# Sample states of an mLSTM layer taken in pairs, with split float32r updates and the normalizer as a 97th row

**Profile.** The page is one execution under the profiler, slowest core; times in us unless marked ns, Lnnn a source line. Parts: engine busy times, 40 slices in busy tenths (PEclk is TensorE's granted clock), DMA queues, the critical chain, the costliest instruction groups (busy, mean ns, idle before and its releaser), DMA issues.

```text
span 2571.0 us, 42256 instructions
## 1 busy us (share of the span) xinstructions
PE 2438.3 (95%) x17979; PEld 2299.7 (89%) x17979; DVE 1749.5 (68%) x2239; ACT 1007.5 (39%) x1423; POOL 100.6 (4%) x205
## 2 busy tenths in 40 slices
PE   6999999999889799999999999999998889999998
PEld 6999999999756489999999999999985569999998
DVE  6878778783345448787786487787854635877866
ACT  5524334543122435343344353333435634433422
POOL 1000000000011200000000100000001010000000
PEclk9999999999888899999999899999998989999999
DMA  5232322222122221332323322322332142232332
GB/s 183 64 105 91 91 83 80 68 71 83 48 76 63 80 66 56 109 91 76 97 66 99 121 83 68 113 66 89 106 119 78 40 141 66 91 90 83 90 92 70
DMA packets 292368, 221.97 MB, mean 86 GB/s; under 512 B 14666, under 2 KB 284258, under 8 KB 292181
## 3 DMA queue, kind: packets, MB, share of 16 engines
q1 hardware_dynamic: 283028, 185.84, 24.2%
q0 software_dynamic: 9152, 33.43, 3.9%
HBM read 206.78 MB, written 12.45 MB: 85 GB/s over the span
## 4 chain that ended last, share of the span: by engine, by line
PE 65%; DVE 23%; DMA 4%; issue 4%; ACT 3%; SPq 1%; DVEq 0%; ACTq 0%
PE psum L1320 21%; PE psum L1256 12%; PE psum L634 10%; DVE wlo L1089 6%; PE psum L659 6%; DMA raw<-in_w_ffn_up 4%; DVE raw L1108 1%; DVE raw L1106 1%; PE psum L2693 1%; DVE mixed L1425 1%; PE psum L672 1%; PE psum L1940 1%; PE psum L1242 1%; DVE raw L1103 1%; DVE hs_lo L1429 1%
## 5 line engine op out<-in xcount | busy, mean ns | idle before, releaser
L1084 ACT ACTIVATE whi<-raw 128x1024 fp32r<-128x1024 f32 (+2 forms) x424 | 409.1, 974 | 719.8 <-PE psum L1320 336.8
L1089 DVE TENSOR_TENSOR wlo<-raw,whi 128x1024 fp32r<-128x1024 f32 (+2 forms) x424 | 473.8, 1119 | 159.0 <-ACT whi L1084 158.5
L1256 PE MATMUL psum<-act_hi,whi 128*128 128x288 f32 x1040 | 307.5, 296 | 5.0 <-DVE wlo L1089 4.8
L1256 PE MATMUL psum<-act_lo,whi 128*128 128x288 f32 x1040 | 306.0, 294 | 0.0
L1256 PE MATMUL psum<-act_hi,wlo 128*128 128x288 f32 x1040 | 305.9, 294 | 0.0
L1320 PE MATMUL psum<-hs_hi,whi 128*128 128x288 f32 x1408 | 302.7, 296 | 2.0 <-DVE hs_lo L1429 1.8
L1320 PE MATMUL psum<-hs_lo,whi 128*128 128x288 f32 x1408 | 302.0, 295 | 0.0
L1320 PE MATMUL psum<-hs_hi,wlo 128*128 128x288 f32 x1408 | 302.0, 295 | 0.0
L1256 PE MATMUL psum<-bx_hi,whi 128*128 128x288 f32 x960 | 286.4, 298 | 6.9 <-DVE mixed L1422 3.5
L1256 PE MATMUL psum<-bx_hi,wlo 128*128 128x288 f32 x960 | 284.2, 296 | 0.0
L1256 PE MATMUL psum<-bx_lo,whi 128*128 128x288 f32 x960 | 280.5, 292 | 0.0
(11 more groups left out here) (472 smaller groups left out, 4712.8 us busy)
## 6 DMA issues: line engine op xcount, KB each, us to landing
raw<-in_w_ffn_up SPq DMA_DIRECT2D x352, 256.0 KB, 3.6
raw<-in_w_ffn_down SPq DMA_DIRECT2D x96, 384.0 KB, 3.1
raw<-in_w_ffn_down SPq DMA_DIRECT2D x32, 256.0 KB, 2.7
raw<-in_w_out SPq DMA_DIRECT2D x16, 512.0 KB, 4.4
raw<-in_w_in_a SPq DMA_DIRECT2D x14, 512.0 KB, 4.8
raw<-in_w_in_a SPq DMA_DIRECT2D x16, 384.0 KB, 3.9
raw<-in_w_kv SPq DMA_DIRECT2D x12, 512.0 KB, 4.1
vpg<-in_cache_v POOLq DMA_DIRECT2D x16, 384.0 KB, 4.2
```

The lines of the kernel that those rows point to most:

```text
L1084: act.activation(hi_slots[W.slot[v]][:, 0:n], raw_q[quarter][:, 0:n], ACT.Copy).then_inc(S.part_hi, 1)
L1089: dve.tensor_tensor(lo_slots[W.slot[v]][:, 0:n], raw_q[quarter][:, 0:n], hi_slots[W.slot[v]][:, 0:n].bitcast(F32), ALU.subtract).then_inc( ...
L1256: last = pe.matmul(psum[:, bank + s, 0:HALF], w[:, k, s, :], a[name][:, k, :], start=(k == 0 and step == 0), stop=(k == QD - 1 and step == 2))
```

**Old kernel.**

| what | value |
|---|---|
| time, median of 3 runs | 2587.69 us (2587.37 to 2594.58) |
| the profiled execution's own time | 2572.59 us |
| span of the profiled execution | 2571.0 us |
| PE, busy | 2438.3 us (95%) |
| VectorE, busy | 1749.5 us (68%) |
| ScalarE, busy | 1007.5 us (39%) |
| mean granted TensorE clock | 0.973 of full speed |
| chain that ended last, by engine | PE 65%, VectorE 23%, DMA 4%, issue 4%, ScalarE 3% |

**Task.**

```python
cq = jnp.einsum('bhed,bthd->bthe', C, q) * w_inter.transpose(0, 2, 1)[..., None]
num = jnp.einsum('bhts,bshd->bthd', w, v) + cq
den = jnp.sum(w, axis=-1) + w_inter * jnp.einsum('bhd,bthd->bht', n, q)
den = jnp.maximum(jnp.abs(den), jnp.exp(-m_t)).transpose(0, 2, 1)[..., None]
h = num / den
...
C_new = decay[..., None, None] * C + jnp.einsum('bhs,bshe,bshd->bhed', w_end, v, k)
n_new = decay[..., None] * n + jnp.einsum('bhs,bshd->bhd', w_end, k)
...
hA = (rms_norm(hA, g_h) * o).reshape(B, L, D_MAIN).astype(h.dtype)
```

**Patch.**

- Samples are taken two at a time, in the order 0, 5, 1, 6, 2, 7, 3, 4. Both old states are turned into two PSUM banks, and ScalarE copies each with its normalizer in one operation.
- The products with the queries use 32 columns of TensorE for each sample of a pair, side by side; the first pair's products and the second pair's turning stand ahead of the prompt's new state.
- The updates use float32r and 32 rows for each sample: eight tokens stand four times among the rows, as high times high, high times low, low times high, and zero. `v_rows` (by 32 small loads, once), `k_thrice` (by ScalarE, per head) and the masks in `stack` and `w_rows` make these rows.
- The normalizer is row 96 of each state and is loaded, turned, updated and stored with it; the matmuls made for it apart, `wv_b`, `w_end_b`, `n_t` and `decay_b` go.
- The head norm of the head before is cut in four: the sum of squares stays where it was, the other three parts stand behind the first, second and third pair of state updates of VectorE.

The core of the diff:

```diff
+        ORDER = (0, 5, 1, 6, 2, 7, 3, 4)
+
+        def carried(i, first=0, last=DH):
 
             slot = i % NC
             at = 2 * DA * (slot % 4)
-            return spare_parts[slot // 4][0:DH, at:at + 2 * DA].rearrange("p (e d) -> p e d", e=2)
+            return spare_parts[slot // 4][first:last, at:at + 2 * DA].rearrange("p (e d) -> p e d", e=2)
...
+        k_thrice = e_all[0:DH, 0:512].rearrange("p (d n) -> p d n", d=2)
+        w_thrice = e_all[96:100, 0:256]
+
+        def repeat(act, dst, src, rows):
+
+            return act.activation(dst.rearrange("p (b q t) -> p b q t", q=4, t=NS),
+                                  src.rearrange("p (b t) -> p b t", t=NS).unsqueeze(2).broadcast_to([rows, NB, 4, NS]), ACT.Copy)
...
+            step(dve.tensor_reduce(stack[:, :], own[:, :].rearrange("p (r q) -> p q r", q=4), AX, ALU.add))
+            step(dve.tensor_tensor(stack[:, 0:1], stack[:, 0:1], stack[:, 1:2], ALU.subtract))
+            step(dve.tensor_tensor(stack[:, 0:1], stack[:, 0:1], stack[:, 2:3], ALU.subtract))
...
+            step(dve.tensor_scalar(w_rows[:, 0, :, :].rearrange("p g h -> p (g h)"), psum[:, 3, 0:8], stack[:, 0:1], None, ALU.mult))
+            dve.tensor_scalar(w_rows[:, 1, :, :], w_rows[:, 0, :, :], stack[:, 2:3], None, ALU.mult)
...
             for g in range(HA * NB // 2):
                 if g >= NG:
-                    sp.wait_ge(state_stored[g % NG], 32 * (g // NG))
+                    sp.wait_ge(state_stored[g % NG], 64 * (g // NG))
                 for i in (2 * g, 2 * g + 1):
-                    sp.dma_start(carried(i), I["state_C"][0, i % NB, i // NB].rearrange("(e p) d -> p e d", p=DH)) \
+                    h, b = i // NB, ORDER[i % NB]
+                    sp.dma_start(carried(i), I["state_C"][0, b, h].rearrange("(e p) d -> p e d", p=DH)) \
                         .then_inc(state_loaded[g % NG], 16)
+                    sp.dma_start(carried(i, DH, DH + 1), I["state_n"][0, b, h:h + 1, :].unsqueeze(1).broadcast_to([1, 2, DA])) \
+                        .then_inc(state_loaded[g % NG], 16)
+                if g == NG - 1:
+                    sp.dma_start(gh_b[:, :], I["g_h_a"][0].rearrange("h d -> (h d)").partition_broadcast(P)).then_inc(S.gh_loaded, 16)
+                    for r in range(4):
+                        for q in range(4):
+                            for x in range(2):
+                                at = 32 * x + NS * r
+                                sp.dma_start(v_rows[32 * r + NS * q:32 * r + NS * q + NS, x, :, :], v_nat[at:at + NS, 4, :, :]) \
+                                    .then_inc(S.gh_loaded, 16)
...
             for i in range(HA * NB):
-                h, b = i // NB, i % NB
+                h, b = i // NB, ORDER[i % NB]
                 pool.wait_ge(S.state_new, i + 1)
                 pool.dma_start(O["C_sample"][0, b, h].rearrange("(e p) d -> p e d", p=DH), carried(i)) \
                     .then_inc(state_stored[i // 2 % NG], 16)
-                if b == NB - 1:
+                pool.dma_start(O["n_sample"][0, b, h:h + 1, :], carried(i, DH, DH + 1)[:, 1, :]).then_inc(state_stored[i // 2 % NG], 16)
+                if i % NB == NB - 1:
                     pool.wait_ge(S.heads_state, h + 1)
                     pool.dma_start(O["C_prompt"][0, 0, h].rearrange("(e p) d -> p e d", p=DH), rinv[0:DH, 0:2 * DA].rearrange("p (e d) -> p e d", e=2)).then_inc(S.head_stored, 16)
-                    pool.dma_start(O["n_prompt"][0, :, h], sumsq[0:1, 0:DA]).then_inc(S.head_stored, 16)
-                    pool.dma_start(O["n_sample"][0, :, h], sumsq[0:NB, DA:2 * DA]).then_inc(S.head_stored, 16)
+                    pool.dma_start(O["n_prompt"][0, :, h], rinv[DH:DH + 1, DA:2 * DA]).then_inc(S.head_stored, 16)
...
+                def turn_states(p):
+
+                    pe.wait_ge(state_loaded[p], 64 * (h + 1))
+                    for x in range(2):
+                        i = h * NB + 2 * p + x
+                        for d in range(2):
+                            for e in range(2):
+                                at = d * (DA + 1) + e * DH
+                                last = pe.transpose(psum[0:DH, 3 + 4 * x, at:at + DH + e], carried(i, 0, DH + e)[:, e, d * DH:(d + 1) * DH],
+                                                    ident[0:DH + e, 0:DH + e])
+                        last.then_inc(S.state_turned, 1)
+
+                def nums(p):
+
+                    pair = h * NB // 2 + p
+                    pe.wait_ge(S.state_turned_copied, 2 * pair + 2)
+                    for d in range(2):
+                        for x in range(2):
+                            r = ORDER[2 * p + x] % 4
+                            last = pe.matmul(psum[32 * x:32 * x + 32, 6, 0:DA + 1], tmp[d][0:DH, 160 * x + 32 * r:160 * x + 32 * r + 32],
+                                             turned[:, 2 * (pair % 2) + x, d, :], start=False, stop=(p == 3 and d == 1), skip_group_check=True)
+                    last.then_inc(S.num_sample, 1)
+
+                pe.wait_ge(S.exponents_ready, h + 1)
+                turn_states(0)
...
+                pe.wait_ge(S.k_thrice, h + 2)
+                for g in range(2):
+                    for d in range(2):
+                        last = pe.transpose(psum[:, 2, 256 * g + d * DH:256 * g + (d + 1) * DH],
+                                            k_thrice[:, d, g * P:(g + 1) * P], ident[0:DH, 0:DH])
                 last.then_inc(S.k_turned, 1)
 
-                def turn_state(b):
-
-                    i = h * NB + b
-                    pe.wait_ge(state_loaded[i // 2 % NG], 32 * (i // NC + 1))
-                    if b or h:
-                        pe.wait_ge(S.state_turned_copied, i)
-                    for d in range(2):
-                        for e in range(2):
-                            last = pe.transpose(psum[0:DH, 3, (2 * d + e) * DH:(2 * d + e + 1) * DH],
-                                                carried(i)[:, e, d * DH:(d + 1) * DH], ident[0:DH, 0:DH])
-                    last.then_inc(S.state_turned, 1)
-
-                turn_state(0)
-
-                pe.wait_ge(S.wv_ready, h + 1)
+                nums(0)
+                turn_states(1)
+
+                pe.wait_ge(S.wv_ready, 2 * h + 1)
                 for e in range(2):
                     for s in range(4):
-                        pe.matmul(psum[0:DH, 0, e * DA:(e + 1) * DA], wv[:, s, e * DH:(e + 1) * DH], k_nat[:, s, :],
-                                  start=(s == 0), stop=(s == 3))
-                for s in range(4):
-                    pe.matmul(psum[0:1, 7, 0:DA], cols[:, s, 32 + h:33 + h], k_nat[:, s, :], start=(s == 0), stop=(s == 3))
-                pe.matmul(psum[0:NB, 7, DA:2 * DA], w_end_b[:, :], k_nat[0:NSA, 4, :], start=True, stop=True) \
-                    .then_inc(S.prompt_state, 1)
-
-                for b in range(NB):
-                    i = h * NB + b
-                    pe.wait_ge(S.state_turned_copied, i + 1)
-                    for d in range(2):
-                        last = pe.matmul(psum[0:NSA, 6, 0:DA + 1], tmp[d][0:DH, b * NSA:(b + 1) * NSA], turned[:, i % 2, d, :],
-                                         start=False, stop=(b == NB - 1 and d == 1), skip_group_check=True)
-                    last.then_inc(S.num_sample, 1)
-                    if b < NB - 1:
-                        turn_state(b + 1)
-                    if b >= 2:
-                        pe.wait_ge(S.state_new, i - 1)
+                        last = pe.matmul(psum[0:DH + 1, 0, e * DA:(e + 1) * DA], wv[:, s, e * DH:(e + 1) * DH + 1], k_nat[:, s, :],
+                                         start=(s == 0), stop=(s == 3))
+                last.then_inc(S.prompt_state, 1)
+
+                pe.wait_ge(S.wv_ready, 2 * h + 2)
+                for p in range(4):
+                    if p:
+                        nums(p)
+                        if p < 3:
+                            turn_states(p + 1)
+                        pe.wait_ge(S.state_new, h * NB + 2 * p)
                     for e in range(2):
-                        last = pe.matmul(psum[0:DH, 1 + b % 2, e * DA:(e + 1) * DA],
-                                         wv_b[0:NSA, b * DA + e * DH:b * DA + (e + 1) * DH], k_nat[0:NSA, 4, :],
-                                         start=True, stop=True)
-                    last.then_inc(S.update_ready, 1)
+                        for x in range(2):
+                            r = 32 * (ORDER[2 * p + x] % 4)
+                            last = pe.matmul(psum[0:DH + 1, 1 + x, e * DA:(e + 1) * DA], wv_rows[r:r + 32, x, e * DH:(e + 1) * DH + 1],
+                                             k_rows[r:r + 32, x, :], start=True, stop=True)
+                            if e == 1:
+                                last.then_inc(S.update_ready, 1)
...
-                    head_norm_act(act, h - 1)
-                for b in range(NB):
-                    i = h * NB + b
-                    act.wait_ge(S.state_turned, i + 1)
```

(133 more changed lines are left out.)

88 lines of the change are left out of this document (45 added, 43 removed).

**Predicted.** TensorE sets the loop's pace before the change, VectorE after it. Some 7.5 us less per head, 30 us in four, against 2 to 5 us of late loads in the first, gave about -27 us: 2560 us, range 2541 to 2578.

**Outcome.** The edit saved 1.4% of the run time.

The changed kernel takes 2549.82 us (median of 4 runs, 2545.32 to 2555.95), the kernel before 2587.53 us (median of 4, 2580.29 to 2594.58): ratio 0.9856, 95% interval 0.982 to 0.9892.

A forecast was written before the change was run, and what follows sets the result against it.

The forecast's parts named there:

- the cause that was named: Loop over the samples: TensorE's work falls from 4.2 to about 2.1 us per pair, and VectorE then sets the pace.
- the sum: Whole kernel: some 30 us gained in four heads, less the first head's late loads, about -27 us.
- the products of a pair: Loop over the samples: column blocks running side by side take about 0.8 us per pair instead of 1.6.
- the update: Loop over the samples: without repeated passes and on different rows, 0.4 us per pair for 1.64.
- VectorE sets the pace: Loop over the samples: two state updates and one head norm part take 2.4 us, 2.5 us with gaps.
- The loop: Each head's loop over the samples: three pairs, a last one and the start make about 10 us, 6.7 us less.
- The stretch ahead of the loop: Per head: the normalizer's matmuls save about 1.5 us; first products and turnings give about 0.5 us back.
- The forecast's average of 7.5 us per head: Loop and the stretch ahead of it: some 7.5 us less per head, 30 us in four.
- a little more: Second head: gains slightly more than the others, as its head norm was waited for; no size given.
- The first head: VectorE waits for 33 loads behind 16 state loads: 0.4 us per issue, 20 us, 2 to 5 us late.
- The way to the other side: Loops at half TensorE clock, first head's loads 15 us late: about 2597 us; slower was given 0.03.

**Why the prediction was right, and where its terms were not.**

The forecast was 2560 us with a range of 2541 to 2578 us, and the kernel took 2549.8 us, 1.4% less than before. The direction, the range and the cause that was named held; two terms of the sum were too small and offset each other.

**The main cause: less work of TensorE in the loop over the samples, by two samples side by side.** The prediction said that the products of a pair would take 0.8 us instead of 1.6 us and the update 0.4 us instead of 1.64 us; the trace has 0.78 and 0.42 us. With 0.82 us of turning TensorE works 2.0 us for a pair instead of 4.2 us, VectorE sets the pace with 2.37 us as forecast, and a head's loop went from 17.0 to 8.6 us. That is 8.4 of the 12.0 us by which the second to fourth head became shorter. With the gain on TensorE undone (one block of 64 columns, float32 updates on shared rows) a pair took 3.74 us, all of it TensorE, the loop 12.9 us, the stage that holds the four heads 163.3 us instead of 144.6 us, and the kernel's ratio to the one before went from 0.9856 to 0.9952, with intervals that do not overlap. The Trainium skill's page "TensorEngine Tiling (Array Packing)", section Key Properties, says that different tiles of the array can load weights and multiply in parallel; the trace agrees: 1.45 us to 0.78 us for a pair on two column blocks, 1.47 us to 0.82 us for the same float32 updates on two row blocks.

So work side by side, with float32r, is worth 4.3 of the 8.4 us in a loop. The other 4.1 us stayed when it was undone: the first pair's products and the second pair's turning no longer stand in the loop but ahead of it (1.45 + 0.82 us in that run), and a pair takes 3.74 us where two samples took 4.18. Of the net gain in the stage the undoing took two thirds (18.7 of 28.8 us), but of the 12.0 us per head only 4.3: the net gain is small because the first head lost.

**The parts alone say little.** With one block of 64 columns alone the stage grew by 5.3 us, with float32 updates on different rows alone it shrank by 2.4 us; neither ratio (0.9895 and 0.9847) lies clear of 0.9856. Where TensorE needs 2.0 us for a pair, the pair takes 2.37 us, by VectorE (two updates and a part of the norm) and the way over ScalarE's copy; with 2.42 us it takes 2.42, with 3.74 us it takes 3.74. The run with all undone also put both samples on the same rows, up to 10 of its 18.7 us (0.65 us in each of sixteen pairs, an estimate). No run has float32r updates on shared rows, so how much float32r alone would have kept is open.

**The loop: sized a little too long.** "About 10 us per head, 6.7 us less" was 8.6 us, 8.4 us less. The start of the loop was overestimated: the first pair's products and the second pair's turning stand ahead of it.

**The stretch ahead of the loop: the term that was too small.** The prediction gave it 1.5 us for the normalizer's matmuls and took back 0.5 us. The second to fourth head got 4.6, 4.0 and 2.1 us shorter there. The matmuls that are gone were 1.8 us. The rest is TensorE's waits and its granted clock, which the sum left out. By the chain of the kernel before (the end of the head norm, the copy of the keys and the prompt's state in the second head, then the numerators of the third and fourth):

```profile
732.78 1.17 DVE h_nat L2040
...
735.04 0.95 DVE k_nat L2087
736.30 4.52 PE psum L1980 x16
...
772.01 6.27 PE psum L1953 x20
...
812.82 6.35 PE psum L1953 x20
```

The second head's numerators already ran at full clock; there TensorE had waited 3.9 us for VectorE's copy, a wait that went, and the prompt's state behind it took 2.6 us instead of 4.5. In the third and fourth head the numerators took 3.5 us instead of 6.3. There the first pair's turning fills part of the time in which TensorE waits for VectorE behind the scores. With that turning put back behind the keys, the numerators of two heads took 6.2 and 6.3 us again and the stage grew by 9.6 us, 6.5 of them in these numerators and the matmuls just ahead of them; most of the rest is the turning itself with ScalarE's copy, which then stand on the chain. The ratio of 0.9898 is not clear of 0.9856, so this rests on the traces. The clock also took some back: the first matmul of each of these heads took 2.0 us instead of 1.1. The forecast's average of 7.5 us per head became 12.0 us in these three heads (41.8 to 29.8 us).

**The head norm: no gain in time from its new place.** The prediction let the second head gain "a little more" by it. With the whole norm put back ahead of the loop the ratio was 0.9847, not distinguishable from 0.9856, the loop 1 us shorter, and TensorE waited 0.4 us for the keys behind the norm, where it had waited 3.9 us in the second head before. So that wait went chiefly because VectorE has less to do there (the product `wv_b`, 1.75 us per head, is gone) and not because the norm moved; the normalizer's own row and this smaller work were not undone by themselves.

**The first head: the price of a small load was too low.** The prediction took 0.4 us per issue and a delay of 2 to 5 us. The 32 loads took 0.67 us each on SyncE's queue, behind sixteen loads of 0.4 to 0.6 us for states and normalizers, 30.8 us of issuing instead of 20. VectorE's product that TensorE waited for behind the scores began 14.5 us after these were ready. The first head got 7.1 us longer, where the sum had it about 4 us shorter. With half of the loads on GpSimd's queue and the other half ahead of most state loads VectorE's wait fell from 18.6 to 4.0 us, the first head took 36.7 us, 11.3 us less than before the change, and the stage fell by 21 us; the ratio was 0.9799.

**So the sum was right by offset, which is luck**: about 13 us more gain in three heads, 11 us more loss in the first one; the stage gained 28.8 us where the sum was 27 us. The medians differ by 37.7 us, 9 us more than the stage; the timed runs of the kernel before spread over 14 us, and no trace here assigns the rest.

**The way to the other side came in half.** The prediction's strongest way to a slower kernel was half the clock through the loops together with loads 15 us late in the first head. The loads did come that late, by 14.5 us. The clock did not fall: in the loops it was 0.89 to 1.00 of full speed, and the products and turnings took 0.78 and 0.82 us. It fell behind them, to 0.65 in the 12 us after the second head's loop, where the next head's first matmul took 2.04 us instead of 1.09.

**What to carry to other kernels.**

Small matmuls that share the array by rows or columns are worth counting as a pair, and a part that is undone alone can say little when another engine covers it: undo them together as well, with no further edit in that run. Many small loads cost issue time on one queue, 0.5 us on GpSimd's and 0.67 us on SyncE's here; count the whole queue ahead of the first instruction that needs the last of them, and spread them over queues if that comes late. When work is moved, look which idle time of TensorE it fills, since the clock of the next stretch may hang on it.

**What was not expected of the hardware.**

A difference of 0.8 us in idle time went with the granted clock of what followed. Between scores and numerators TensorE idled about 1.0 us in the changed kernel and ran the numerators at full clock (2.4 GHz, 3.46 us); with 1.8 us of idle time it ran them at half clock (1.2 GHz, 6.2 us) in two of three heads, and in two of four of the kernel before. By stretches (length; busy time of PE, its weight load, VectorE, ScalarE, GpSimd; granted clock, DMA share, GB/s), first the run with the late turning, then the changed kernel:

```profile
738.20:745.40 7.20, 7.20 (x25) 6.74 (x26) 1.86 (x2) 2.26 (x4) 0.00 (x0) 0.55 0.00 0
```

```profile
738.00:742.10 4.10, 4.06 (x24) 3.81 (x25) 1.92 (x2) 2.31 (x4) 0.00 (x0) 1.00 0.00 0
```

A busier TensorE may cost nothing for the same reason, but that is not shown: the kernel with float32 updates had more work on it in each loop, and two of its last three heads began with 1.09 us instead of about 2.0 us for the same matmul. With the small loads split and the loops as they were, one of three heads began so too.

Splitting the small loads over two queues, half of them ahead of most state loads, brought the last one home 15.4 us earlier in the stage although their bytes were the same. The Trainium skill's page "DMA: Bandwidth & Descriptors", section Issuing engines are not separate DMA queues, says that starting DMAs from several engines saves only the sequencer's time to start them; the trace agrees, and here that time was nearly the whole cost: 21.4 us of issuing on one queue, 11.1 and 7.9 us on two at the same time. By the queue's rows 10.3 us come from the second queue and 6.7 us from the earlier place; the last load landed no faster, 3.8 us after it was issued instead of 2.2.
